# A hybrid attention and expert block on 8 cores: logit products regrouped by kind, two expert routes up front, gate weights made between dot products

## The chip, the cores and the metric

The kernel runs on the 8 cores of one Trainium2 chip, on two dies (cores 0 to 3 and 4 to 7). Every core computes 64 of the 512 tokens, and repeats for itself what it needs of all tokens. The cores exchange nothing. The metric is the device time of one execution in microseconds, that of the slowest core.

## What is computed

One layer of a block in float32, for 512 tokens of width 1024, cut to what matters:

```python
h = rms_norm(x, attn_norm)
qa, ka, va, cq, ckv, kr, gates = split(h @ w_in)
ya = diff_attention(rms_norm(qa), rms_norm(ka), va, rel_bias, lam)   # 4 heads, two maps each
ya = rms_norm(ya, da_out_norm) @ da_proj
q  = rms_norm([q_nope, rope(q_rope)])          # 8 heads, 128 + 64 columns
k  = rms_norm([k_nope, rope(kr)])              # the rope half is shared by all heads
yb = softmax(mask(q @ k.T)) @ v @ mla_proj
x  = x + (sigmoid(gates[0]) * ya + sigmoid(gates[1]) * yb) @ w_out
h2 = rms_norm(x, ffn_norm)
s1, i1 = top_k(scores[half 0], 16)             # 8 heads, 128 keys a half
s2, i2 = top_k(scores[half 1], 16)
top, pos = top_k(s1[:, None] + s2[None, :], 16)
eidx = the pair of keys as a number below 16384
gate = softmax(top)
a = gelu(sum_d h2[d] * u_table[eidx, d])
x = x + sum_k gate[k] * a[k] * v_table[eidx[k]]
```

## The kernel before

The work is written out by hand in one order for each engine; semaphores alone tie them together.

**Layout.** A core's 64 tokens stand twice on the 128 partitions. Half g of the partitions holds them for one half of the heads, maps or columns. A product into such a tile is therefore two products with 64 columns of weights each, one for each half of the output's partitions (`dest[g * OWN:(g + 1) * OWN]`).

**Weights.** SP streams all weights in the order of `STREAM` through four slots of 2 MB (`ring0` to `ring3`). It asks for the next one when PE, or whoever reads the slot, has signalled (`used`). L335 is that load.

**Logits.** `scores(a)` on PE makes tile a of eight in one of two PSUM banks. Tiles 0 to 3 are the differential maps (L465). Tiles 4 to 7 are the other attention (L470, L471): for each half g a nope product over 128 rows of `kn`, then a rope product over 64 rows of `kr_gained`, accumulated on it. Every fp32 product runs as two passes, so it leaves two records. DVE (`logits_of`, L1068 to L1072) scales the bank's content, adds the bias or the mask and takes the maximum; ACT takes the exponential (L829); PE turns the tile (`turn_probs`, L485 and L486). `scores(a)` waits until DVE has scaled tile a - 2. The order on PE is tiles 4 and 5, two turnings, tile 6, eight transpositions of the latent keys, tile 7; then the products of the weights with x (L624) alternate with turnings. The later products read weights from the ring and are mostly L403.

**Queries and keys of the experts.** After h2, four rounds k: PE makes the query product of round k (L403), ACT copies it to SBUF with a scale (`query_out`, L785), PE transposes it, ACT copies that, PE multiplies it with the keys, ACT copies the scores (`score_outs`).

**Routing.** `route(k)` on DVE finds the 16 best of each half (`top16`, L1272 to L1280), the 16 best pairs (L1296 and the same again), subtracts the best (L1299, `shifted`), finds the expert numbers (L1302 to L1312, `numbered`), waits for ACT's exponential (`pick_exps(k)`, L1003, `pick_exp`) and makes the gate weights: sum, reciprocal, product and a product with an identity that gives 16 diagonal matrices (L1316 to L1320, `gated`).

**Units.** There are 64 units, 16 a round. For unit i, POOL gathers 128 rows of 1024 floats of u by the numbers of the round (0.52 MB), and of v (both L383); both use eight places each, in what were the four ring slots. POOL's order is u of unit i, then v of unit i - 4. From unit 8 on, u waits for dot product i - 7 (`dotted`), v for PE's sum of unit i - 8. DVE makes the dot product (L1332), ACT the gelu (L1017) and the diagonal matrix with the unit's weight (L785, `weighed`), PE multiplies it with the row of v and sums in one bank (L775). Route 0 stands ahead of the units. Routes 1, 2 and 3 stand ahead of dot products 0, 8 and 22:

```python
for i in range(UNITS):
    if i in ROUTED_AT:
        route(ROUTED_AT[i])
    dve.wait_ge(u_in[i % DEEP], 16 * (i // DEEP + 1))
```

ACT has `pick_exps(0)` between its copies of rounds 1 and 2, and the others ahead of gelu 0, 8 and 22. Exponential and gelu need different tables; ACT loads one (ACT_TABLE_LOAD) where the function changes.

Of the kernel before, what the change touches and what calls it, by code (L numbers as in the profile page):

```python
# [27 lines left out]
OWN = T // CORES  # L28
# [13 lines left out]
KEYS, TOPK, PEER_HEADS = 128, 16, 8  # L42
# [7 lines left out]
DIAGS = 8  # L50
LOG_EXP_TABLES = "natural_log_exp_and_others"

ROUTED_AT = {0: 1, 8: 2, 22: 3}


G_ATTN, G_DAQ, G_DAK, G_DAOUT, G_QLAT, G_KVLAT, G_MQN, G_MQR, G_MKN, G_MKR, G_LAM, G_COLS = (
# [48 lines left out]
def program(nc, dram, out):  # L105
# [5 lines left out]
    def sem(name):  # L111
        return nc.alloc_semaphore(name)
# [91 lines left out]
    def expert_rows(table, k):  # L204
# [19 lines left out]
    k_mm, k_sq, k_out, ks_mm, k_mean, k_guess, k_inv, ckv_done = (sem(n) for n in (  # L224
        "k_mm", "k_sq", "k_out", "ks_mm", "k_mean", "k_guess", "k_inv", "ckv_done"))
# [52 lines left out]
    DA_TILES, TILES = DA_HEADS, DA_HEADS + PAIRS  # L278
# [5 lines left out]
    K_CKV, K_ROPE, K_NOPE = 2 * DA_HEADS, 2 * DA_HEADS + RC, 2 * DA_HEADS + RC + 1  # L284
# [3 lines left out]
    def square_no(k):  # L288

        return k if k < K_ROPE else k - 1  # L290
# [26 lines left out]
    with stack, nc.Block() as block:  # L317
# [77 lines left out]
        def _(pe):  # L395
# [61 lines left out]
            def scores(a):  # L457
                dest = bank[a % 2]
                if a >= 2:
                    pe.wait_ge(scaled, a - 1)  # L460
                for g in range(2):
                    part = dest[g * OWN:(g + 1) * OWN, :]
                    own = slice(g * OWN, (g + 1) * OWN)
                    if a < DA_TILES:
                        last = mm(part, qaT[:, a, own], ka[:, 2 * a + g, :], start=True, stop=True)  # L465
                    else:
                        j = a - DA_TILES
                        if g == 0:
                            pe.wait_ge(k_out, square_no(K_NOPE + 2 * j + 1) + 1)
                        mm(part, qnT[:, j, own], kn[:, 2 * j + g, :], start=True, stop=False)  # L470
                        last = mm(part, qrT[:, j, own], kr_gained[:], start=False, stop=True)  # L471
                last.then_inc(scored, 1)

# [140 lines left out]
            for pair in range(DC // 2):  # L614
# [5 lines left out]
                dest = bank[G_BANKS[pair]]  # L620
# [160 lines left out]
        def _(act):  # L781
# [166 lines left out]
            for pair in range(DC // 2):  # L948
                a = DA_TILES + pair
# [30 lines left out]
            for half in range(2):  # L980
                cols = slice(half * 256, (half + 1) * 256)
# [8 lines left out]
            def query_out(k):  # L990
                act.wait_ge(pq_mm, k + 1)
                copy(pq[:, k * 256:(k + 1) * 256], bank[PQ_BANKS[k]][:, 0:256], small[:, 6:7]).then_inc(pq_out, 1)

            def score_outs(k):
                act.wait_ge(pqT_mm, k + 1)
                copy(pqT[:, k * 256:(k + 1) * 256], bank[5][:, 0:256]).then_inc(pqT_out, 1)
                if k >= 1:
                    act.wait_ge(score_mm, k + 1)
                    copy(score[:, k * 256:(k + 1) * 256], bank[SCORE_BANKS[k]][:, 0:256]).then_inc(score_out, 1)

            def pick_exps(k):
                act.wait_ge(shifted, k + 1)
                nc.scalar.activation(pick[:, 2, k], pick[:, 2, k], ACT.Exp).then_inc(pick_exp, 1)  # L1003
# [3 lines left out]
            for k in range(1, ROUNDS):  # L1007
                query_out(k)
                score_outs(k)
                if k == 1:  # L1010
                    pick_exps(0)

            for i in range(UNITS):
                if i in ROUTED_AT:
                    pick_exps(ROUTED_AT[i])
                act.wait_ge(dotted, i + 1)
                nc.scalar.activation(gelu[:, i:i + 1], dots[:, i:i + 1], ACT.Gelu, scale=small[:, 6:7]).then_inc(gelued, 1)  # L1017
                act.wait_ge(gelued, i + 1)
                act.wait_ge(gated, i // TOPK + 1)
                if i >= DIAGS:  # L1020
                    act.wait_ge(summed, i - DIAGS + 1)
                copy(weighted_eye[:, i % DIAGS, :], gate_eyes[i // TOPK // 2][:, i // TOPK % 2, i % TOPK, :], gelu[:, i:i + 1]
                     ).then_inc(weighed, 1)

        @block.vector
        def _(dve):
# [223 lines left out]
            parts = [slice(half * 256, (half + 1) * 256) for half in range(2)]  # L1250
# [34 lines left out]
            def route(k):  # L1285
# [5 lines left out]
                else:  # L1291
# [19 lines left out]
                cols = slice(k * TOPK, (k + 1) * TOPK)  # L1311
                v.scalar_tensor_tensor(chosen[:, cols], pick[:, 0, k], float(KEYS), pick[:, 1, k], ALU.mult, ALU.add  # L1312
                                       ).then_inc(numbered, 1)

                dve.wait_ge(pick_exp, k + 1)
                chain(v.tensor_reduce(gate_sum[:, k:k + 1], pick[:, 2, k], AX_X, ALU.add))  # L1316
                chain(v.reciprocal(gate_sum[:, k:k + 1], gate_sum[:, k:k + 1]))
# [3 lines left out]
                                gate[:, cols].unsqueeze(2).to_broadcast(eyes), ALU.mult).then_inc(gated, 1)  # L1321

            route(0)
            dve.wait_ge(h2_spread, 1)

            for i in range(UNITS):
# [3 lines that stand above are left out]
                if i >= 1:  # L1330
                    dve.wait_ge(dotted, i)
                v.tensor_tensor_reduce(product, expert_rows(0, i % DEEP), h2_rows, 1.0, 0.0, ALU.mult,  # L1332
                                       ALU.add, dots[:, i:i + 1]).then_inc(dotted, 1)
            dve.wait_ge(summed, UNITS)
            v.tensor_tensor(merged, x2, bank[7], ALU.add).then_inc(finished, 1)

# [114 lines left out]
```

## Time and profile before

| | us |
|---|---|
| three timed runs, median | 471.44 |
| lowest and highest | 471.42, 472.0 |
| the profiled execution, its own time | 471.21 |
| span of its slowest core (core 3) | 469.3 |
| spans of all cores | 449.9 to 469.3 |
| busy on core 3: PE, DVE, ACT, POOL | 340.1, 211.6, 145.7, 144.2 |
| mean GB/s of core 3 over the span | 266 |

The profile is that of the slowest core unless another is named. The span runs from the first to the last instruction; the own time has 1.9 us more around it. PE is TensorE's matmuls, PEld its weight loads, DVE VectorE, ACT ScalarE, POOL GpSimd, SPq the queue of SP. A number like 128*64 128x512 in a PE row is rows*columns of the weights and the shape of the data that moves. The bracket at the end of a row is the time for which the engine was idle before it, and who ended that; "remote" stands where no event in the profile does. DMA share is the mean busy share of the core's 16 DMA engines.

### The profile page before, as it was taken

What the parts mean: (1) busy time and instruction counts of PE and PEld (TensorE: products, weight loads), DVE (VectorE), ACT (ScalarE), POOL (GpSimd) and SP (SyncE); (2) the same over time, 40 slices, a digit from 0 to 9 for tenths busy, and PEclk for the clock granted to TensorE, in tenths of its full rate; (3) what the DMA queues carried; (4) which work ended last, traced back from release to release, by engine and by line L of the source; (5) the groups of instructions that cost most, each with busy time, mean ns of one, the idle gap of its engine ahead of it and who ended that gap; (6) DMA issues with size and microseconds to landing.
All of it is one profiled execution on the core that took longest, in us unless ns stands there. A gap on an engine that the chain in (4) does not pass through costs nothing.

```text
span 469.3 us, 4419 instructions; the slowest of 8 cores (449.9 to 469.3 us)
## 1 busy us (share of the span) xinstructions
PE 340.1 (72%) x1550; PEld 161.9 (34%) x1550; DVE 211.6 (45%) x439; ACT 145.7 (31%) x330; POOL 144.2 (31%) x153
## 2 busy tenths in 40 slices
PE   0799999999899999998882353444566545656566
PEld 0376677766355367665451100100101100101111
DVE  2941542233757640021295473954773334344351
ACT  3441742452559232150220341332132111221220
POOL 2971000000000000000027173476375666655420
PEclk9999999999799999999998575665555565555567
DMA  8999969654962741679969699599999999999992
GB/s 219 288 343 305 293 176 271 213 182 148 299 200 68 290 180 43 233 285 319 328 242 303 222 288 362 172 301 335 329 334 332 342 304 310 322 328 310 334 388 118
DMA packets 24600, 125.06 MB, mean 266 GB/s; under 512 B 2783, under 2 KB 2911, under 8 KB 21124
## 3 DMA queue, kind: packets, MB, share of 16 engines
q0 software_dynamic: 18720, 68.17, 44.2%
q1 hardware_dynamic: 5420, 55.39, 36.8%
q10 hardware_dynamic: 440, 1.24, 0.9%
q8 instruction: 12, 0.20, 0.2%
q14 instruction: 8, 0.07, 0.1%
HBM read 124.52 MB, written 0.27 MB: 266 GB/s over the span
## 4 chain that ended last, share of the span: by engine, by line
PE 40%; DMA 26%; POOL 12%; DVE 8%; issue 6%; another core or an unknown queue 5%; ACT 1%; SPq 0%; POOLq 0%; DVEq 0%; ACTq 0%
DMA ring<-in_v,chosen 11%; PE wide_bank L403 11%; PE wide_bank L425 8%; POOL ring L383 7%; DMA ring<-in_u,chosen 7%; DMA ring<-in_w 6%; DVE region_c L1332 3%; PE wide_bank L624 3%; PE wide_bank L432 3%; PE wide_bank L775 2%; POOL x_sum L365 2%; POOL x_sq L363 2%; DMA ring<-in_xT 2%; PE wide_bank L471 2%
## 5 line engine op out<-in xcount | busy, mean ns | idle before, releaser
L775 PE MATMUL wide_bank<-ring,region_c 128*64 128x512 f32 x256 | 112.8, 981 | 90.0 <-issue 40.7
L383 POOL DMA_INDIRECT ring<-in_u,chosen x64 | 60.2, 940 | 246.9 <-DVE chosen L1312 205.8
L1332 DVE CUSTOM_DVE_ANT_0 region_c<-ring,wide_bank 128x1024 f32<-128x1024 f32 x64 | 78.1, 1221 | 82.8 <-issue 41.8
L775 PEld LDWEIGHTS wide_bank<-ring,region_c 128*64 128x64 f32 x256 | 19.9, 192 | 182.3 <-issue 145.1
L425 PE MATMUL wide_bank<-x_part,w_part 128*128 128x512 f32 x264 | 66.5, 404 | 15.7 <-DVE x_part L1107 14.4
L383 POOL DMA_INDIRECT ring<-in_v,chosen x64 | 60.0, 938 | 48.9 <-PE wide_bank L775 18.8
L425 PEld LDWEIGHTS wide_bank<-x_part,w_part 128*128 128x128 f32 x264 | 48.9, 191 | 31.4 <-issue 14.3
L1017 ACT ACTIVATE region_b<-region_b,small 128x1 f32<-128x1 f32 x64 | 18.9, 295 | 126.9 <-DVE region_b L1332 77.5
L1033 DVE TENSOR_TENSOR w_part<-ring,w_part 128x1024 fp32r<-128x1024 f32 x11 | 15.6, 1419 | 44.5 <-ACT w_part L785 44.3
L403 PE MATMUL wide_bank<-ring,region_b 128*64 128x256 f32 x256 | 29.6, 381 | 2.3 <-DMA ring<-in_w 2.2
L403 PEld LDWEIGHTS wide_bank<-ring,region_b 128*64 128x64 f32 x256 | 17.8, 137 | 12.5 <-DMA ring<-in_w 2.7
L403 PE MATMUL wide_bank<-ring,hoT 128*64 128x256 f32 x192 | 21.9, 381 | 0.0
L813 ACT ACTIVATE squares<-wide_bank 128x512 f32<-128x512 f32 x18 | 10.7, 593 | 32.6 <-PE wide_bank L425 24.1
L785 ACT ACTIVATE w_part<-ring 128x1024 fp32r<-128x1024 f32 x11 | 11.6, 1058 | 18.2 <-DMA ring<-in_w 18.2
L403 PEld LDWEIGHTS wide_bank<-ring,hoT 128*64 128x64 f32 x192 | 13.5, 137 | 8.7 <-issue 2.6
L432 PE MATMUL wide_bank<-ckv_part,uk_part 128*128 128x512 f32 x48 | 14.0, 438 | 2.3 <-issue 2.3
L624 PE MATMUL wide_bank<-weightT,ring 128*128 128x256 f32 x64 | 14.5, 379 | 0.0
L1107 DVE SCALAR_TENSOR_TENSOR x_part<-ring,consts,x_part 128x512 fp32r<-128x512 f32 x8 | 11.8, 1536 | 1.5 <-ACT x_part L785 1.5
L624 PEld LDWEIGHTS wide_bank<-weightT,ring 128*128 128x128 f32 x64 | 11.8, 190 | 1.4
L432 PEld LDWEIGHTS wide_bank<-ckv_part,uk_part 128*128 128x128 f32 x48 | 9.4, 206 | 8.2 <-issue 5.6
L725 PE MATMUL wide_bank<-consts,region_a 128*128 128x128 f32 x8 | 2.0, 334 | 13.8 <-ACT region_a L785 13.8
L1236 DVE TENSOR_TENSOR logits<-wide_bank,rtotal 128x512 f32<-128x512 f32 x1 | 0.7, 691 | 24.8 <-PE wide_bank L649 24.8
(235 smaller groups left out, 387.1 us busy)
## 6 DMA issues: line engine op xcount, KB each, us to landing
ring<-in_w SPq DMA_DIRECT2D x18, 2048.0 KB, 14.6
ring<-in_w SPq DMA_DIRECT2D x2, 1536.0 KB, 9.9
ring<-in_w SPq DMA_DIRECT2D x2, 1152.0 KB, 7.8
ring<-in_w SPq DMA_DIRECT2D x4, 512.0 KB, 11.5
ring<-in_xT SPq DMA_DIRECT2D x4, 512.0 KB, 9.8
ring<-in_xtok SPq DMA_DIRECT2D x1, 2048.0 KB, 10.4
region_a<-in_w SPq DMA_DIRECT2D x1, 2048.0 KB, 7.5
bias<-by_distance POOLq DMA_DIRECT2D x2, 512.0 KB, 19.2
```

Of the source, the lines that this page charges most:

```text
L383: nc.gpsimd.indirect_dma_start(expert_rows(table, i % DEEP), None, dram["uv"[table]][:, :], bass.IndirectOffsetOnAxis(ap=chosen[:, i:i + 1 ...
L403: ins = mm(dest[g * OWN:(g + 1) * OWN, col:col + width], left(c, g), right[:, c, g * width:(g + 1) * width], start=(first and c == order[0 ...
L425: last = mm(dest, w_part[k % 2][a][:, c * P:(c + 1) * P], x_part[b][:, c, :], start=(c == 0 and n == 0), stop=(c == DC - 1 and n == 2))
L432: last = mm(dest, uk_part[a][:, c, col:col + P], ckv_part[b][c], start=(c == 0 and n == 0), stop=(c == RC - 1 and n == 2))
L624: last = mm(dest[:, k * 256:(k + 1) * 256], x_tok[:, b, c * P:(c + 1) * P], weightT[:, b, :], start=(b == 0), stop=(b == TB - 1))
L775: last = mm(bank[7][g * OWN:(g + 1) * OWN, :], weighted_eye[:, i % DIAGS, :], expert_rows(1, i % DEEP)[:, g * HALF:(g + 1) * HALF], start= ...
L785: return nc.scalar.activation(dest, source, ACT.Copy, scale=scale)
L813: nc.scalar.activation(squares[:, n % 4, :], source, ACT.Square).then_inc(k_sq, 1)
L1017: nc.scalar.activation(gelu[:, i:i + 1], dots[:, i:i + 1], ACT.Gelu, scale=small[:, 6:7]).then_inc(gelued, 1)
L1033: v.tensor_tensor(w_part[k % 2][1][:], key_weights(k), w_part[k % 2][0][:].bitcast(F32), ALU.subtract).then_inc(w_lo, 1)
L1107: v.scalar_tensor_tensor(x_part[1][:, c, :], ring[0][:, c * T:(c + 1) * T], gain(G_ATTN + c), x_part[0][:, c, :].bitcast(F32), ALU.mult, A ...
L1332: v.tensor_tensor_reduce(product, expert_rows(0, i % DEEP), h2_rows, 1.0, 0.0, ALU.mult, ALU.add, dots[:, i:i + 1]).then_inc(dotted, 1)
```

## The change

Three edits. In `scores`, a tile of the second attention makes both nope products and then both rope products. On DVE, `route(0)` and `route(1)` both stand ahead of the wait for `h2_spread` and the units; the gate weights are taken out of `route` and made by `gates_of(k)`, behind dot products 0, 3, 11 and 25. On ACT, the exponentials of rounds 0 and 1 stand behind all copies of the four rounds, and those of rounds 2 and 3 ahead of gelu 9 and 23.

```diff
-ROUTED_AT = {0: 1, 8: 2, 22: 3}
+ROUTED_AT = {8: 2, 22: 3}
+GATED_AT = {0: 0, 3: 1, 11: 2, 25: 3}
...
-                for g in range(2):
-                    part = dest[g * OWN:(g + 1) * OWN, :]
-                    own = slice(g * OWN, (g + 1) * OWN)
-                    if a < DA_TILES:
+                parts = [(dest[g * OWN:(g + 1) * OWN, :], slice(g * OWN, (g + 1) * OWN)) for g in range(2)]
+                if a < DA_TILES:
+                    for g, (part, own) in enumerate(parts):
                         last = mm(part, qaT[:, a, own], ka[:, 2 * a + g, :], start=True, stop=True)
-                    else:
-                        j = a - DA_TILES
-                        if g == 0:
-                            pe.wait_ge(k_out, square_no(K_NOPE + 2 * j + 1) + 1)
+                else:
+                    j = a - DA_TILES
+                    pe.wait_ge(k_out, square_no(K_NOPE + 2 * j + 1) + 1)
+                    for g, (part, own) in enumerate(parts):
                         mm(part, qnT[:, j, own], kn[:, 2 * j + g, :], start=True, stop=False)
+                    for part, own in parts:
                         last = mm(part, qrT[:, j, own], kr_gained[:], start=False, stop=True)
                 last.then_inc(scored, 1)
...
             for k in range(1, ROUNDS):
                 query_out(k)
                 score_outs(k)
-                if k == 1:
-                    pick_exps(0)
+            pick_exps(0)
+            pick_exps(1)
 
             for i in range(UNITS):
-                if i in ROUTED_AT:
-                    pick_exps(ROUTED_AT[i])
+                if i - 1 in ROUTED_AT:
+                    pick_exps(ROUTED_AT[i - 1])
...
+            def gates_of(k):
+
+                cols = slice(k * TOPK, (k + 1) * TOPK)
                 dve.wait_ge(pick_exp, k + 1)
...
             route(0)
+            route(1)
             dve.wait_ge(h2_spread, 1)
...
                                        ALU.add, dots[:, i:i + 1]).then_inc(dotted, 1)
+                if i in GATED_AT:
+                    gates_of(GATED_AT[i])
```

How the order changes. On PE, tiles 4 and 5 of the logits (qnT is the nope side of the queries, kr_gained the rope keys), before:

```order
L449 MATMUL wide_bank<-squares,ones 64x512 x2
L470 MATMUL wide_bank<-region_a,qnT 64x512
L471 MATMUL wide_bank<-kr_gained,qrT 64x512
L470 MATMUL wide_bank<-region_a,qnT 64x512
L471 MATMUL wide_bank<-kr_gained,qrT 64x512
```

and of the change:

```order
L450 MATMUL wide_bank<-squares,ones 64x512 x2
L470 MATMUL wide_bank<-region_a,qnT 64x512 x2
L472 MATMUL wide_bank<-kr_gained,qrT 64x512 x2
L470 MATMUL wide_bank<-region_a,qnT 64x512 x2
L472 MATMUL wide_bank<-kr_gained,qrT 64x512 x2
```

The four products of a tile stand in two pairs of equal shape; none is added or removed.

On DVE, from the numbers of round 1 to the first dot product, and now to the second (chosen are the numbers, squares the diagonal matrices; ISA is the dot product), before:

```order
L1312 SCALAR_TENSOR_TENSOR chosen<-region_b 128x16 [waits dve_inner]
L1316 TENSOR_REDUCE gate_sum<-region_b 128x1 [waits pick_exp]
L1317 RECIPROCAL gate_sum<-gate_sum 128x1 [waits dve_inner]
L1318 TENSOR_SCALAR region_b<-region_b,gate_sum 128x16 [waits dve_inner]
L1320 TENSOR_TENSOR squares<-consts,region_b 128x1024 [waits dve_inner]
L1332 ISA region_c,region_b<-ring,wide_bank 128x1024 [waits u_in0]
```

and of the change:

```order
L1313 SCALAR_TENSOR_TENSOR chosen<-region_b 128x16 [waits dve_inner]
L1337 ISA region_c,region_b<-ring,wide_bank 128x1024 [waits u_in0,h2_spread]
L1337 ISA region_b 128x1
L1320 TENSOR_REDUCE gate_sum<-region_b 128x1 [waits pick_exp]
L1321 RECIPROCAL gate_sum<-gate_sum 128x1 [waits dve_inner]
L1322 TENSOR_SCALAR region_b<-region_b,gate_sum 128x16 [waits dve_inner]
L1324 TENSOR_TENSOR squares<-consts,region_b 128x1024 [waits dve_inner]
L1337 ISA region_c,region_b<-ring,wide_bank 128x1024 [waits dotted,u_in1]
```

The first dot product stands ahead of the wait for ACT's exponential, the second behind it.

On ACT, from the last copy of scores to the first gelu, before:

```order
L785 ACTIVATE region_a<-wide_bank,small 128x256 [waits pq_mm]
L785 ACTIVATE region_a<-wide_bank 128x256 [waits pqT_mm]
L785 ACTIVATE region_a<-wide_bank 128x256 [waits score_mm]
L1003 ACTIVATE region_b<-region_b 128x16 [waits shifted]
L1017 ACT_TABLE_LOAD
```

and of the change:

```order
L786 ACTIVATE region_a<-wide_bank,small 128x256 [waits pq_mm]
L786 ACTIVATE region_a<-wide_bank 128x256 [waits pqT_mm]
L786 ACTIVATE region_a<-wide_bank 128x256 [waits score_mm]
L1004 ACTIVATE region_b<-region_b 128x16 [waits shifted] x2
L1018 ACT_TABLE_LOAD
```

The exponential of round 0, which stood ahead of the copies of round 2, is now the first of the two behind the copies of round 3.

## Rows read from the trace of the kernel before

**Rows 1.** Span and mean granted TensorE clock of the slowest core of each die

```profile
core 3: 469.3 us, clock 0.792
...
core 7: 457.0 us, clock 0.791
```

**Rows 2.** Stretches of core 3: length, busy time by engine, PEclk, DMA share, GB/s

```profile
148.00:169.00 21.00, 21.00 (x71) 6.99 (x69) 13.14 (x28) 9.28 (x20) 0.00 (x0) 1.00 0.55 201
...
264.00:271.00 7.00, 3.26 (x10) 0.99 (x12) 6.46 (x11) 3.13 (x7) 2.95 (x4) 0.53 0.28 62
...
295.00:301.00 6.00, 2.73 (x8) 0.71 (x8) 5.53 (x9) 1.93 (x6) 2.18 (x3) 0.50 0.18 41
301.00:458.00 157.00, 90.55 (x198) 15.45 (x196) 73.36 (x142) 36.08 (x107) 91.50 (x98) 0.54 0.99 328
```

**Rows 3.** The same view of core 5, on the other die

```profile
248.00:264.00 16.00, 6.51 (x14) 1.29 (x16) 11.99 (x23) 5.17 (x16) 12.48 (x14) 0.50 1.00 331
264.00:290.00 26.00, 16.04 (x36) 2.50 (x32) 19.73 (x52) 7.97 (x20) 18.05 (x19) 0.58 0.99 331
```

**Rows 4.** Timeline of PE at the logits: start, us, line, tiles, form

```profile
149.11 1.08 PE L449 MATMUL wide_bank<-squares,ones 128*64 128x512 f32 x4
150.02 1.02 PE L470 MATMUL wide_bank<-region_a,qnT 128*64 128x512 f32 x2
150.97 1.07 PE L471 MATMUL wide_bank<-kr_gained,qrT 64*64 64x512 f32 x2
151.97 1.07 PE L470 MATMUL wide_bank<-region_a,qnT 128*64 128x512 f32 x2
...
157.98 2.05 PE L485 MATMUL wide_bank<-diag,logits 128*128 128x128 f32 x16
...
168.99 0.66 PE L486 MATMUL wide_bank<-consts,logits 128*128 128x128 f32 x4
```

**Rows 5.** Timeline of DVE at the logits; in brackets the idle time before

```profile
154.99 0.75 DVE L1068 SCALAR_TENSOR_TENSOR logits<-wide_bank,factor,region_c 128x512 f32<-128x512 f32 x1
...
164.07 0.75 DVE L1068 SCALAR_TENSOR_TENSOR logits<-wide_bank,factor,region_c 128x512 f32<-128x512 f32 x1 [3.12 <-PE wide_bank L471]
```

**Rows 6.** Timeline of all engines where the gathers begin

```profile
245.54 3.62 PE L403 MATMUL wide_bank<-ring,region_b 128*64 128x256 f32 x32
...
260.56 0.47 ACT L785 ACTIVATE region_a<-wide_bank,small 128x256 f32<-128x256 f32 x1 [14.42 <-remote]
...
263.94 0.17 DVE L1316 TENSOR_REDUCE gate_sum<-region_b 128x1 f32<-128x16 f32 x1 [10.82 <-ACT region_b L1003]
...
265.75 1.21 DVE L1332 CUSTOM_DVE_ANT_0 region_c<-ring,wide_bank 128x1024 f32<-128x1024 f32 x1
...
267.12 1.22 DVE L1332 CUSTOM_DVE_ANT_0 region_c<-ring,wide_bank 128x1024 f32<-128x1024 f32 x1
267.24 0.93 POOL L383 DMA_INDIRECT ring<-in_u,chosen  x1 [10.13 <-DVE region_b L1332]
...
268.44 0.94 POOL L383 DMA_INDIRECT ring<-in_v,chosen  x1 [0.27 <-issue]
```

**Rows 7.** Timeline of all engines around the third routing

```profile
277.31 1.28 ACT L1003 ACT_TABLE_LOAD   x1
...
282.63 0.18 DVE L1295 CAST top_f<-top_i 128x32 f32<-128x32 uint32 x1 [3.15 <-remote]
...
290.64 0.43 DVE L1278 MAX8 best<-region_a 128x8 f32<-128x256 f32 x1 [1.69 <-remote]
...
294.39 0.17 DVE L1312 SCALAR_TENSOR_TENSOR chosen<-region_b 128x16 uint32<-128x16 f32 x1
...
296.29 1.22 DVE L1332 CUSTOM_DVE_ANT_0 region_c<-ring,wide_bank 128x1024 f32<-128x1024 f32 x1
```

**Rows 8.** Waits of the queue of SP: who for whom, us, times, longest

```profile
SPq L335 <- PE wide_bank L403: 93.4, 15, 13.7
```

## The prediction, made before the changed kernel ran

> **What bounds the kernel now.** I began with the view of the cores. The slowest is core 3 with a span of 469.3 us; the slowest of the other die is core 7 with 457.0, at the same clock (0.792 and 0.791) [rows 1]. The sum below is made for core 3, against its own execution (471.21 us). The three timed runs have their median at 471.44, so I add 0.2 at the end.
>
> Next the busy time by stretches. From 148 to 169 us PE is busy 21.00 of 21.00 us while the DMA engines have a share of 0.55: PE alone paces the logits. From 301 to 458 the DMA share is 0.99 at 328 GB/s: there the expert rows are gathered as fast as they come. In between, core 3 has two holes: 264 to 271 with a share of 0.28, and 295 to 301 with 0.18 [rows 2]. Core 5, on the other die, has none: 1.00 and 0.99 over the same part of its program [rows 3]. So a microsecond of PE before the first gather moves everything behind it, a microsecond of DVE or ACT while gathers are queued moves nothing, and a microsecond in a hole moves the end of core 3.
>
> Does the weight stream let PE's gain through? The queue of SP waited 93.4 us, 15 times, for PE's products to free a slot [rows 8]: the loads are issued by PE's progress, so they start earlier with it.
>
> **Part 1, the logit products.** A tile has four fp32 products (nope and rope, for each half of the output's partitions). Now they stand nope, rope, nope, rope, and the starts are 150.02, 150.97, 151.97: 0.95 and 1.00 us each, no two at once [rows 4]. Just ahead of them stand two products of equal shape for the two halves (the sums of squares, L449): both passes of both together take 150.02 - 149.11 = 0.91 us [rows 4]. The two halves use different columns of the array and run side by side when they are neighbours of one shape. The change makes such neighbours of the nope pair and of the rope pair. A tile costs 4 x 0.99 = 3.95 now and, at 0.95 to 1.00 a pair, 1.95 then: 2.0 saved. Four tiles: **-8.0 us**. Bounds: with 0.91 a pair, -8.5; if the 64x64 rope products do not run side by side (the trace has no such pair), only the nope half is saved, 4 x 1.0 = -4.0. I take 8.0, since the nearest pair row differs only in the rows used.
>
> What would be late next: the third tile reuses the bank of the first and needs the first tile's scaling, which ends at 154.99 + 0.75 = 155.74 [rows 5]. PE would get there at 150.02 + 2 x 1.95 + 2.05 for the turnings between (L485, x16 [rows 4]) = 155.97. That just fits. For the third tile DVE had been idle 3.12 us waiting for PE [rows 5], so it has room to keep up; the next stage begins at 161 instead of 168.99 [rows 4]. A wait of some tenths here is inside the bounds.
>
> **Part 2, both routes up front.** Leaving the gate weights out of the first route lets the second one start earlier by the gate work, about 1.8 us (263.94 to 265.75 [rows 6]). Its numbers are needed only by the 17th gather, so this is worth nothing. Nor is the h2 wait's new place.
>
> The point is the wait of DVE for ACT's exponentials. On core 3 PE's fourth query product starts at 245.54 and takes 3.62 us, but the ACT copy behind it starts at 260.56, after 14.42 us that the profile puts down to something unknown [rows 6]. The exponentials stand behind that copy, DVE waits 10.82 us for the second of them, and the first dot product starts at 265.75, the second at 267.12; POOL, which had waited 10.13 us for a freed slot, then goes on [rows 6]. After the change the first dot product stands ahead of that wait, one costs 267.12 - 265.75 = 1.37 us. Behind the wait stand seven dot products then instead of eight: **-1.4 us**. But the gate work of the first round, which was done before the wait, now lies behind it too: **+1.8 us**. Both first exponentials now stand behind the late copy; the second one did before, so the wait ends at the same point.
>
> The early dot product frees a slot: one more row of u and the row of v behind it can be asked for, 2 x 0.52 MB / 328 GB/s = 3.2 us of transfers inside the first hole. I count them at nothing. They are the same transfers, taken from the next burst, which then runs dry 3.2 us sooner, and the end of the second hole is set by DVE (route, then dot product), not by transfers. Between both ends (0 and -3.2) I take 0, because of that second hole.
>
> **Part 3, gate work of the last two rounds between dot products.** In round three the gate work lies between the instruction that makes the numbers (294.39 + 0.17) and the dot product at 296.29 [rows 7], 1.7 us in the second hole. It moves behind four dot products. POOL issues a gather every 1.20 us (267.24, 268.44 [rows 6]) and needs a dot product only for every second one, so dot products at 1.37 us are ahead of it and the later 1.7 us are covered. It comes off the hole: **-1.7 us**. Parts 2 and 3 together: -1.4 + 1.8 - 1.7 = **-1.3 us**. For the last round all lies under a DMA share of 0.99 [rows 2]: 0.
>
> The exponentials of these rounds now come after the next gelu. One table load takes 1.28 us and was hidden in the route [rows 7]; now two of them and the exponential, about 2.8 us, delay one gated unit. The gather that needs this unit is some ten issues away, so 0; if it were paid in both rounds, +5.6. The Trainium skill (ScalarE: Activation LUTs, "What ACT_TABLE_LOAD costs") puts each switch at about 2.66 us with its drain. By that estimate the delay is some 5.5 us a round, still under those ten issues of 1.2 us.
>
> **Sum.** -8.0 - 1.3 = -9.3 on 471.2, or 461.9; with 0.2 for the median **462.1 us**.
>
> **Rivals.**
> A. The rope products do not run side by side: -4.0 - 1.3, 466.1 us. For it: no such pair in the trace. Against: the two use the same columns and partitions of the output as the pair that does. By the Trainium skill (TensorEngine Tiling, "Key Properties") a change of tiling mode drains the array, and tiles of one mode are independent; by that it would not occur. Chance 0.12.
> B. The unknown stalls follow POOL's bursts. In the third route DVE has waits for something unknown (3.15 us at 282.63, the last 1.69 at 290.64 [rows 7]); core 5 shows no hole. If such stalls end a few us after POOL's last issue, then the second burst, shorter by the two gathers moved into the first (2.4 us of issuing), releases DVE 2.4 us sooner and the first burst's release is 1.2 us later: -1.2 more, 460.9; if they shrink with it, up to -3.2, 458.9. Chance 0.17.
> C. The stalls of this die do not come at all in the new order: core 3 falls to about the level of the other die's slowest, 457.0 - 8, with 2 for what lies around the span: 451. Nothing in the change removes their cause. Chance 0.03.
> D. Slower. POOL and DVE now work at the same time during the first burst, and a stall like the first (260.56 - 245.54 - 3.62 = 11.4 us [rows 6]) comes once more, in the gate work or the dot products behind it: +11.4 - 9.3 = +2.1, 473.5 us. It decides from 10.2 us of additional stall on. Against it: DVE ran its second route through the first burst already. Chance 0.04.
> E. The nope and rope halves stay serial, as if each product drained the array: only -1.3, 470.1. Against: the row of the pair. Chance 0.04.
>
> **The numbers.** The forecast has 0.60, with its own range of 460 to 464 (bounds -8.5 to -7, and 1 us on the holes). A, B and the forecast hold 0.89 together; 458.5 to 467 covers them. A measurement of this kernel can tell about 0.2%, 1 us, from no change. Faster: the forecast, A, B, C, E, 0.94 after a little for what I have not thought of; same 0.02; slower 0.04.
>
> **What would show it.** Right: on PE the nope lines and rope lines of a tile in fours, about 1 us each, and the products after the logits start near 161; POOL's first gather 8 us earlier; two more gathers issued before the first hole; ACT's copy still late on die 0; the table load after the first gelu of a round. Wrong: rope products 2 us a tile (A); hole two ends more than 12 us earlier (B); ACT's copy of the fourth query without a long wait on core 3 (C); a new wait of DVE of over 10 us (D). Another slowest core than core 3 would also break the sum.

## The result and the profile after

The changed kernel took 457.79 us (median of 4 runs, 457.18 to 461.66), the kernel before on the same chip 471.72 (471.42 to 474.32): ratio 0.9714, interval 0.9666 to 0.9761. The medians differ by 13.9 us where 9.3 were forecast (by the ratio it is 13.5), and 457.79 is 0.7 us below the range's lower end. Two later comparisons gave 0.9727 (0.9649 to 0.9806) and 0.9755 (0.9719 to 0.9791), by the ratio 12.9 and 11.5 us less. Some executions of these kernels are slower, many of them with one die at a lower granted clock (one of the kernel before took 501.34 us, with die 0 at 0.70 to 0.72); all ratios and means over timed runs leave such executions out.

The cores in the profiled execution: the slowest is still core 3, 13.3 us shorter than in [rows 1]; core 7 lost 5.5. In the four timed runs the slowest is core 3, 1, 6 and 3.

```profile
core 3: 456.0 us, clock 0.787
...
core 7: 451.5 us, clock 0.788
```

PE at the logits of core 3, as in [rows 4]. L470 are now two nope products, L472 two rope products:

```profile
145.64 1.08 PE L450 MATMUL wide_bank<-squares,ones 128*64 128x512 f32 x4
146.55 1.03 PE L470 MATMUL wide_bank<-region_a,qnT 128*64 128x512 f32 x4
147.51 1.08 PE L472 MATMUL wide_bank<-kr_gained,qrT 64*64 64x512 f32 x4
148.52 1.08 PE L470 MATMUL wide_bank<-region_a,qnT 128*64 128x512 f32 x4
149.53 1.08 PE L472 MATMUL wide_bank<-kr_gained,qrT 64*64 64x512 f32 x4
150.53 2.05 PE L486 MATMUL wide_bank<-diag,logits 128*128 128x128 f32 x16
...
152.51 1.08 PE L470 MATMUL wide_bank<-region_a,qnT 128*64 128x512 f32 x4
...
157.57 0.66 PE L487 MATMUL wide_bank<-consts,logits 128*128 128x128 f32 x4
```

Two products now take what one took: starts 0.96 and 1.01 us apart for a pair, 1.97 and 2.01 us a tile. From the first nope product to the stage behind the logits it is 157.57 - 146.55 = 11.02 us, before 168.99 - 150.02 = 18.97: 7.95 saved. The third tile (152.51) begins as soon as the turnings end. This stage began 3.5 us earlier than in the profile before. That is no work of the change: it began at 142.7 to 150.0 on the eight cores before, 142.7 to 146.6 after, and again at 149.8 on two cores of an experiment (`e8_late_gates_in_route`).

So core 3's 13.3 us are made up of 3.5 by the late start of this stage in the profile before, 7.3 from there to the first gather (242.66 - 150.02 = 92.64 us before, 231.87 - 146.55 = 85.32 now), and 2.5 from the first gather to the end (226.6 before, 224.1 now). The change itself accounts for 9.8 of them.

The stretches of core 3 that answer to [rows 2], with the same columns:

```profile
255.00:262.00 7.00, 5.08 (x12) 1.39 (x14) 6.57 (x12) 3.47 (x9) 3.35 (x4) 0.50 0.58 200
281.00:287.00 6.00, 2.20 (x6) 0.52 (x8) 5.46 (x13) 4.31 (x9) 2.92 (x4) 0.50 0.63 214
...
287.00:445.00 158.00, 94.84 (x198) 16.21 (x198) 74.06 (x142) 36.15 (x108) 91.81 (x97) 0.52 0.99 322
```

Both holes, stretches in which the transfers run dry, are still there, and both are about half filled. The shares of 0.28 and 0.18 mean 7 x 0.72 = 5.0 and 6 x 0.82 = 4.9 us without transfers before; now it is 7 x 0.42 = 2.9 and 6 x 0.37 = 2.2. That is 4.8 us less idle time, where the sum had 1.3: **a step of the sum failed here**. Only 2.5 us of it reach the end of core 3. The long stretch behind the holes ran at 322 GB/s, before at 328, and by these two rates (an estimate) the same bytes took 158 x (1 - 322/328) = 2.9 us more.

The first hole, timeline of all engines, as in [rows 6]:

```profile
231.87 1.03 POOL L384 DMA_INDIRECT ring<-in_u,chosen  x1 [194.38 <-DVE chosen L1313]
...
240.46 1.22 DVE L1337 CUSTOM_DVE_ANT_0 region_c<-ring,wide_bank 128x1024 f32<-128x1024 f32 x1
...
251.16 0.47 ACT L786 ACTIVATE region_a<-wide_bank,small 128x256 f32<-128x256 f32 x1 [15.80 <-remote]
251.39 0.93 POOL L384 DMA_INDIRECT ring<-in_v,chosen  x1 [3.76 <-remote]
...
254.53 0.17 DVE L1320 TENSOR_REDUCE gate_sum<-region_b 128x1 f32<-128x16 f32 x1 [12.84 <-ACT region_b L1004]
...
256.34 1.22 DVE L1337 CUSTOM_DVE_ANT_0 region_c<-ring,wide_bank 128x1024 f32<-128x1024 f32 x1
...
257.84 0.93 POOL L384 DMA_INDIRECT ring<-in_u,chosen  x1 [5.51 <-DVE region_b L1337]
```

The first dot product starts at 240.46, ahead of the wait; the late copy is still late (15.80 us idle, before 14.42). POOL issues one gather more than before ahead of the hole, 13 and not 12. The row of v behind it (251.39) waited 3.76 us: by `gather` the fifth to eighth row of v need the fourth query product, so POOL waits for the same late signal as ACT, and both go on together. The second dot product comes 24.5 us after the first gather, before 24.5 too (242.66 to 267.12).

The third routing, as in [rows 7]:

```profile
275.46 0.09 DVE L1277 MATCH_VALUE_LOAD region_a<-best,region_a 128x8 f32 x1 [1.69 <-remote]
...
281.15 0.17 DVE L1313 SCALAR_TENSOR_TENSOR chosen<-region_b 128x16 uint32<-128x16 f32 x1
281.27 1.22 DVE L1337 CUSTOM_DVE_ANT_0 region_c<-ring,wide_bank 128x1024 f32<-128x1024 f32 x1
...
283.23 1.28 ACT L1004 ACT_TABLE_LOAD   x1
283.27 0.93 POOL L384 DMA_INDIRECT ring<-in_u,chosen  x1 [8.27 <-DVE region_b L1337]
...
284.52 0.22 ACT L1004 ACTIVATE region_b<-region_b 128x16 f32<-128x16 f32 x1
284.75 1.28 ACT L1018 ACT_TABLE_LOAD   x1
```

The dot product follows the numbers with no gate work between (0.12 us; before 1.90). But from the first instruction of the route (267.3) to its last (281.3) it now takes 14.0 us, before 18.1 (276.5 to 294.6). The same instructions take 9.1 on core 7 of the other die, where they never wait.

### The profile page after: what moved, and what is told of

The parts are those of the page before. It is cut to its first block, busy times and chain, and to the rows that moved or that the text cites. A ratio compares the mean times of both kernels' runs of the same rounds, so it can differ in the third digit from the quotient of the medians.

```text
span 456.0 us, 4419 instructions; the slowest of 8 cores (444.9 to 456.0 us)
## 1 busy us (share of the span) xinstructions
PE 333.4 (73%) x1550; PEld 160.8 (35%) x1550; DVE 211.9 (46%) x439; ACT 145.0 (32%) x330; POOL 146.5 (32%) x153
## 4 chain that ended last, share of the span: by engine, by line
PE 39%; DMA 21%; POOL 19%; issue 7%; another core or an unknown queue 6%; DVE 5%; ACT 1%; SPq 0%; POOLq 0%; DVEq 0%; ACTq 0%
POOL ring L384 14%; DMA ring<-in_v,chosen 13%; PE wide_bank L404 11%; PE wide_bank L426 9%; DMA ring<-in_w 6%; PE wide_bank L625 3%; PE wide_bank L433 3%; PE wide_bank L776 2%; POOL x_sum L366 2%; POOL x_sq L364 2%; DVE region_c L1337 2%; DMA ring<-in_xT 2%; PE wide_bank L450 2%; PE wide_bank L633 2%
## 5 line engine op out<-in xcount | busy, mean ns | idle before, releaser
L776 PE MATMUL wide_bank<-ring,region_c 128*64 128x512 f32 x256 | 116.6, 1018 | 82.2 <-DMA ring<-in_v,chosen 39.6
L776 PEld LDWEIGHTS wide_bank<-ring,region_c 128*64 128x64 f32 x256 | 21.1, 199 | 177.3 <-issue 146.3
L426 PE MATMUL wide_bank<-x_part,w_part 128*128 128x512 f32 x264 | 67.0, 407 | 15.2 <-DVE x_part L1108 14.3
L1034 DVE TENSOR_TENSOR w_part<-ring,w_part 128x1024 fp32r<-128x1024 f32 x11 | 15.6, 1421 | 44.2 <-ACT w_part L786 44.0
L814 ACT ACTIVATE squares<-wide_bank 128x512 f32<-128x512 f32 x18 | 10.7, 592 | 29.8 <-PE wide_bank L426 24.5
L404 PEld LDWEIGHTS wide_bank<-ring,hoT 128*64 128x64 f32 x192 | 13.5, 137 | 8.7 <-issue 2.6
L433 PE MATMUL wide_bank<-ckv_part,uk_part 128*128 128x512 f32 x48 | 12.7, 407 | 1.9 <-issue 1.9
L726 PE MATMUL wide_bank<-consts,region_a 128*128 128x128 f32 x8 | 2.0, 334 | 15.2 <-ACT region_a L786 15.2
L1108 DVE SCALAR_TENSOR_TENSOR x_part<-ring,consts,x_part 128x512 fp32r<-128x512 f32 x8 | 12.4, 1616 | 0.0
L625 PEld LDWEIGHTS wide_bank<-weightT,ring 128*128 128x128 f32 x64 | 11.9, 190 | 1.4
L786 ACT ACTIVATE region_c<-squares,region_b 128x64 f32<-128x64 f32 x32 | 11.1, 348 | 2.7 <-remote 1.4
L786 ACT ACTIVATE region_c<-late_eyes,region_b 128x64 f32<-128x64 f32 x32 | 11.1, 348 | 1.0
```

The source lines that it names most:

```text
L404: ins = mm(dest[g * OWN:(g + 1) * OWN, col:col + width], left(c, g), right[:, c, g * width:(g + 1) * width], start=(first and c == order[0 ...
L426: last = mm(dest, w_part[k % 2][a][:, c * P:(c + 1) * P], x_part[b][:, c, :], start=(c == 0 and n == 0), stop=(c == DC - 1 and n == 2))
L433: last = mm(dest, uk_part[a][:, c, col:col + P], ckv_part[b][c], start=(c == 0 and n == 0), stop=(c == RC - 1 and n == 2))
L625: last = mm(dest[:, k * 256:(k + 1) * 256], x_tok[:, b, c * P:(c + 1) * P], weightT[:, b, :], start=(b == 0), stop=(b == TB - 1))
L776: last = mm(bank[7][g * OWN:(g + 1) * OWN, :], weighted_eye[:, i % DIAGS, :], expert_rows(1, i % DEEP)[:, g * HALF:(g + 1) * HALF], start= ...
L786: return nc.scalar.activation(dest, source, ACT.Copy, scale=scale)
```

## The experiments

The kernels were timed in three groups (e1 to e4, e5 to e8, e9 to e12), each on one chip and against its own runs of the kernel before. "Late die" is the die whose ACT copy comes late: die 0 in the profiles of before and after and on the chip of the first and third group (chip 2), die 1 on that of the second (chip 6). Times first; "us" is (ratio - 1) x the median before on that chip (469.96, 471.89, 469.55).

| run | what it is | ratio, interval | us |
|---|---|---|---|
| e1_logits_only | only the logit part | 0.9831, 0.9779 to 0.9883 | -7.9 |
| e2_routing_only | all but the logit part | 0.9933, 0.9902 to 0.9965 | -3.1 |
| e3_gather_after_queries | gathers held | 0.9869, 0.9788 to 0.9950 | -6.2 |
| e4_gates_behind_eight | gates later | 0.9683, 0.9630 to 0.9737 | -14.9 |
| e5_same_as_change | the change | 0.9727, 0.9649 to 0.9806 | -12.9 |
| e6_gates_ahead_of_dots | first dot product back | 0.9756, 0.9702 to 0.9811 | -11.5 |
| e7_third_route_at_six | shorter second burst | 0.9797, 0.9739 to 0.9856 | -9.6 |
| e8_late_gates_in_route | part 3 undone | 0.9807, 0.9738 to 0.9876 | -9.1 |
| e9_logits_again | as e1 | 0.9832, 0.9782 to 0.9882 | -7.9 |
| e10_routing_again | as e2 | 0.9957, 0.9928 to 0.9986 | -2.0 |
| e11_change_again | the change | 0.9755, 0.9719 to 0.9791 | -11.5 |
| e12_gates_behind_eight_again | as e4 | 0.9735, 0.9688 to 0.9783 | -12.4 |

Then what the traces say of the gathers. Each number is the mean of the late die's four cores in the profiled execution: the idle time of ACT before its copy of the fourth query, the length of the third route, the start of dot product 8 counted from the first gather, and the DMA time left idle from 12 to 80 us after the first gather (1 minus the DMA share, summed over slices of 1 us).

| run | copy late | third route | dot 8 | DMA idle |
|---|---|---|---|---|
| before | 13.4 | 17.5 | 52.2 | 8.7 |
| e1, e9 (logits alone) | 13.5, 13.6 | 17.3, 17.0 | 51.9, 51.7 | 8.7, 8.5 |
| e2, e10 (routing alone) | 15.4, 15.4 | 13.5, 13.5 | 48.5, 48.5 | 5.5, 5.3 |
| after, e5, e11 (the change) | 15.4, 15.4, 15.4 | 13.5, 13.3, 13.7 | 48.4, 48.2, 48.6 | 5.1, 5.0, 5.5 |
| e6 | 14.0 | 14.1 | 49.2 | 6.1 |
| e7 | 15.2 | 10.0 | 44.8 | 6.7 |
| e8 | 15.4 | 13.4 | 50.2 | 8.9 |
| e4, e12 | 15.4, 15.4 | 12.3, 10.6 | 39.5, 37.2 | 0.9, 0.7 |

On the other die the third route lasts 9.0 to 9.2 us in every run of this table, and the idle time is 0.6 to 1.1. e3 stands apart and is told below.

### The parts alone: e1, e2, and e9 to e11

e1 takes everything back but `scores`; e2 takes only `scores` back:

```diff
+                for g in range(2):
+                    part = dest[g * OWN:(g + 1) * OWN, :]
...
+                        if g == 0:
+                            pe.wait_ge(k_out, square_no(K_NOPE + 2 * j + 1) + 1)
```

> The kernel before with the logit products regrouped and nothing else. My theory (pairs of equal shape run side by side, 4 tiles x 2.0 us, all of it ahead of the first gather): the eight last `scored` tiles end 8 us earlier against their start, and the time falls by 8.0 us, to 463.5, with the same holes in the transfers on die 0. Rival (the extra gain of the change lies here too, because a shift of the stage also changes core 3's later stalls): 458 to 460.

> The kernel before with the changes of routes, gate weights and exponentials and the old order of the logit products. My sum gave -1.3 us, 470.2. Rival B (the stalls of die 0 follow POOL's bursts, so the second burst's stall on DVE shrinks by 4 us): -5 to -6 us, 466. If core 3's earlier start of the logits (3.5 us in the profile after) was only the luck of that execution, the sum of this gain and that of e1 falls short of the 13.9 us of the change by about 3.

> The logit products alone, beside the routing alone and the whole change on one chip. As in the first measurement, -7.9 us against before. Sizing of the parts: if the two parts simply add, this one and the routing alone make up the whole change.

> The routing alone. If it is worth the same by itself as on top of the logits: -3.1 us as measured, and the whole change -11.0 us. If it is worth more on top of the logits (the comparisons so far: -13.5 and -12.9 for the whole), -3.1 here and -13 for the whole. If the first measurement was low: -5 here.

> The whole change. Additive: -11.0 us (ratio 0.9765). More than the sum: -13 us (0.972).

The logits alone gave -7.9 us twice, against a forecast of -8.0, and left the gathers as they were (17.3 and 8.7 in the table). The routing alone gave -3.1 and -2.0, against -1.3 in my sum and -5 to -6 by the burst theory as the expectation of e2 priced it, so neither price was met; its DMA idle time falls from 8.7 to 5.4 us. From the first gather to the end the late die's cores take 226.8 us on the mean of the three profiles with the old routing (before, e1, e9) and 224.5 on that of the five with the new (after, e2, e5, e10, e11), 2.3 less. In the third group, the means over the runs of the four cores of a die are: late die 463.8 before, 455.9 logits, 461.4 routing, 452.6 both; other die 456.5, 448.5, 456.6, 449.2. So the logits are worth 8 us on every core; the routing is worth 2.4 alone and 3.3 on top of the logits on the late die, and on the other it makes the cores 0.1 and 0.7 longer. The parts' sum on that chip is -9.9, the whole measured -11.5 with an interval of 1.7 either way: that they simply add is not excluded. Why the first comparison showed -13.9 (-13.5 by the ratio) is not explained by a part. The changed kernel was no faster there than in the third group (median 457.79 and 458.43, late die's mean 452.8 and 452.6); the kernel before was slower (471.72 and 469.55).

### Does POOL's burst make the copy late? e3

The first eight gathers of each table wait for all four query products, which PE has done before ACT copies:

```diff
-                    pool.wait_ge(pq_mm, 2 * table + i // 4 + 1)
+                    pool.wait_ge(pq_mm, ROUNDS)
```

> The changed kernel, but POOL holds its first gather until PE's fourth query product is signalled (6.5 us later on core 3). If the late signal (12.7 us on core 3, ACT idle 15.8 us ahead of its copy) is caused by POOL's burst, ACT's copy of the fourth query comes within 6 us of the third on all cores of die 0, the first hole in the transfers vanishes, and the time stays within 3 us of 457.8. If it has another cause (PE's own code, place in the program), the stall stays, the gathers start 17 us later than now, and the time is 465 or more.

Core 3, timelines of ACT and of POOL, then a stretch as in [rows 2]:

```profile
233.11 0.47 ACT L786 ACTIVATE region_a<-wide_bank,small 128x256 f32<-128x256 f32 x1 [3.71 <-PE wide_bank L404]
```

```profile
233.94 1.03 POOL L384 DMA_INDIRECT ring<-in_u,chosen  x1 [197.41 <-PE wide_bank L404]
```

```profile
246.00:262.00 16.00, 8.09 (x18) 1.52 (x20) 8.91 (x26) 2.84 (x9) 12.49 (x14) 0.50 1.00 315
```

With no gather ahead of it the copy waits 3.71 us instead of 15.80, for PE and for nothing unknown; 3.1 to 3.7 on all of die 0. The first hole is gone (share 1.00). So the copy is late because gathers were issued ahead of it. The third route, which still runs beside a burst, lasts 17.4 us on die 0 (mean). The forecast of the time missed: 464.8 us, where within 3 us of 457.8 was expected. The mean first gather comes at 235.6 on die 0 and 237.9 on die 1 (after: 229.0 and 228.7), so both dies start 6.6 and 9.2 us later, where only the late one has 4.2 us of idle time to win (5.1 to 0.9).

Is it the issuing or the transfers? Core 3, as in [rows 2], in the kernel before:

```profile
257.11:260.56 3.45, 0.00 (x0) 0.00 (x0) 0.00 (x0) 0.00 (x1) 0.01 (x1) 0.50 0.99 340
290.70:294.50 3.80, 0.00 (x0) 0.00 (x0) 3.56 (x12) 1.50 (x2) 0.00 (x0) 0.50 0.99 404
```

and in the changed kernel:

```profile
247.63:251.16 3.53, 0.00 (x0) 0.00 (x0) 0.00 (x0) 0.00 (x1) 0.00 (x0) 0.50 1.02 316
```

The first and the third row run from POOL's last gather of the burst to ACT's copy: the copy comes 3.45 and 3.53 us after POOL has stopped (0.2 to 3.6 on the late cores of all profiles but e3's). A share over 1 comes about because a packet counts where it starts. The second row lies behind the last wait of the third route (290.64, [rows 7]). The transfers still have a share of 0.99, POOL issues nothing, and DVE works 3.56 of 3.80 us without such a wait. So transfers at full share are not enough to make the signals late; in these rows the lateness ends some microseconds after POOL has stopped.

### How long a burst lies over the route: e6 and e7

e6 puts round 0's gate work ahead of dot product 0, so that no dot product stands before the wait; e7 puts the third route ahead of dot product 6:

```diff
-GATED_AT = {0: 0, 3: 1, 11: 2, 25: 3}
+GATED_AT = {3: 1, 11: 2, 25: 3}
...
             dve.wait_ge(h2_spread, 1)
+            gates_of(0)
```

```diff
-ROUTED_AT = {8: 2, 22: 3}
+ROUTED_AT = {6: 2, 22: 3}
```

> Round 0's gate work goes ahead of dot product 0 again, all else as the change. So DVE makes no dot product before it waits for the late exponential, and POOL issues two gathers less in its first burst and two more in its second. Stalls follow POOL's bursts: the third route of die 0 lasts 17 to 18 us again instead of 13 to 14, the second hole comes back, and the time is 3 to 5 us above the changed kernel beside it. Forecast (stalls have a length of their own): the third route stays at 13 to 14 us, only the one dot product moves behind the wait: +1.4 us.

> The third route goes ahead of dot product 6 instead of 8, so POOL's second burst, which the dot products before the route release, is four gathers shorter (10 instead of 14, 4.8 us of issuing). Stalls follow POOL's bursts: the third route of die 0 lasts 9 to 11 us instead of 13 to 14; as fewer transfers are queued when it begins, the hole itself may stay: -2 to +1 us against the changed kernel. Stalls of the route's own length: it lasts 13 to 14 us as before and only begins 2.7 us sooner, with 3 to 6 us less of transfers queued over it: 0 to +3 us.

I read for each late core how long POOL kept issuing after the route had begun. Before, and with the logits alone, it is 8.8 to 9.6 us and the route lasts 15.6 to 18.6; in the change (after, e5, e11) 6.8 to 7.2 and 11.3 to 15.1; in e7 4.7 to 4.9 and 9.0 to 11.0. Core 4 of e7, timelines of POOL and DVE:

```profile
262.53 0.93 POOL L384 DMA_INDIRECT ring<-in_v,chosen  x1 [0.31 <-issue]
```

```profile
257.64 0.48 DVE L1273 MAX8 top<-region_a 128x8 f32<-128x128 f32 x2
...
266.45 0.17 DVE L1313 SCALAR_TENSOR_TENSOR chosen<-region_b 128x16 uint32<-128x16 f32 x1
```

POOL stops 4.9 us into the route, and the route takes 9.0 us, as on the undisturbed die. That is what the burst theory gave (9 to 11) and the fixed stall did not (13 to 14). e6 went against the theory as I had stated it: 17 to 18 us, and the route lasted 11.9 to 15.5, mean 14.1. The rival expectation, 13 to 14 us and +1.4 us of time, comes closer in both (-11.5 against -12.9 is +1.4). What follows is an explanation found afterwards. The second burst did get its two gathers back, but round 1's gate work now lies between the dot products that release them, so POOL is further along when the route begins: it issues for 8.0 to 8.4 us over it, not 8.8 to 9.6. That the route is then 0.8 us longer than in e5 (14.1 against 13.3) fits, but is small beside the spread of the cores. The first hole is deeper than in the change (idle 4.7 us against 2.9 between 12 and 35 us from the first gather), the second shallower (1.4 against 2.2). Net, the early dot product is worth 1.1 us of idle time, which I had counted at nothing. The times, with intervals that overlap, cannot tell that.

e7 is no faster than the change although its route is 3.3 us shorter (-9.6 against -12.9, with intervals that overlap): four gathers fewer are queued when the route begins, and the idle time is 6.7 us, not 5.0.

### Part 3 undone: e8

```diff
-GATED_AT = {0: 0, 3: 1, 11: 2, 25: 3}
+GATED_AT = {0: 0, 3: 1}
...
                     route(ROUTED_AT[i])
+                    gates_of(ROUTED_AT[i])
```

ACT's exponential moves ahead of gelu 8 and 22 with it.

> Rounds two and three make their gate weights inside the route again, ahead of dot products 8 and 22, with ACT's exponential ahead of gelu 8 and 22. Forecast: the 1.7 us of gate work in the second hole come back, +1.7 us. Rival: the change's gain among the gathers comes from the shorter second burst alone; what is left of the second hole (0 to 2 us of DMA time) hides most of the gate work: 0 to +0.7 us. If ACT's exponential comes late too, up to +4.

Core 7 (late die), DVE between the numbers of round 2 and dot product 8, and the stretch behind:

```profile
285.74 0.17 DVE L1313 SCALAR_TENSOR_TENSOR chosen<-region_b 128x16 uint32<-128x16 f32 x1
285.83 0.16 DVE L1320 TENSOR_REDUCE gate_sum<-region_b 128x1 f32<-128x16 f32 x1
...
286.49 1.22 DVE L1324 TENSOR_TENSOR late_eyes<-consts,region_b 128x1024 f32<-128x1024 f32 x1
287.63 1.21 DVE L1338 CUSTOM_DVE_ANT_0 region_c<-ring,wide_bank 128x1024 f32<-128x1024 f32 x1
```

```profile
287.00:293.00 6.00, 3.38 (x8) 0.90 (x10) 5.54 (x9) 1.93 (x6) 2.80 (x3) 0.50 0.24 57
```

The dot product comes 1.89 us after the numbers, and the mean start of dot product 8 is 1.9 us later than in e5: the forecast's 1.7 was about right on DVE. The table says 8.9 against 5.0 us idle, but 1.0 of that lies ahead of dot product 8, where both kernels are the same; 2.8 belong to the second hole. In time it is 3.8 us slower than the change, with intervals that overlap; the late die's mean span is 2.5 us longer (455.4 against 452.9). The rival of 0 to 0.7 us is against both rows.

### Gate work out of the burst: e4 and e12

```diff
-GATED_AT = {0: 0, 3: 1, 11: 2, 25: 3}
+GATED_AT = {7: 0, 9: 1, 11: 2, 25: 3}
```

Now eight dot products stand ahead of the wait for the late exponential.

> The changed kernel with the gate weights of rounds 0 and 1 behind dot products 7 and 9 in place of 0 and 3, so that none of the first eight dot products stands behind ACT's late exponential. Theory (hole one and hole two of die 0 are set by DVE standing behind that wait): POOL gets u rows 9 to 15 without waiting for DVE, the third route starts up to 9 us earlier on core 3, hole one is 3 us or less, hole two vanishes, and the time falls by 3 to 6 us, to 452 to 455. Rival (stalls follow the bursts, so a longer burst stalls DVE and PE as much longer): 457 to 459.

> The gate weights of rounds 0 and 1 behind dot products 7 and 9, beside the change on the same chip. The holes of the late die go, so the slowest core is set by transfers: 2 to 3 us below the change, if the first comparison (0.9683 against 0.9714 on another chip) holds; no difference, if the other die's slowest core is what remains.

Core 3 of e12: ACT, the DVE rows around the late stretch, and the stretches:

```profile
252.86 0.47 ACT L786 ACTIVATE region_a<-wide_bank,small 128x256 f32<-128x256 f32 x1 [15.75 <-remote]
```

```profile
257.93 1.22 DVE L1337 CUSTOM_DVE_ANT_0 region_c<-ring,wide_bank 128x1024 f32<-128x1024 f32 x1 [1.31 <-DMA ring<-in_u,chosen]
...
272.08 0.18 DVE L1300 TENSOR_TENSOR region_b<-best 128x16 f32<-128x16 f32 x1 [1.69 <-remote]
```

```profile
245.00:258.00 13.00, 1.81 (x10) 1.01 (x10) 6.17 (x11) 3.03 (x7) 7.39 (x9) 0.50 0.99 319
```

The copy is as late as before (15.75), since POOL's first burst again ends at the row of v that needs the fourth query product. Stalls in the route remain on this core, and almost nothing is lost: DVE now waits for transfers (1.31 us), no longer the transfers for DVE. The idle time falls from 5 to below 1 us. The late die's mean falls from 452.6 to 448.4 us in the third group, the other die's from 449.2 to 447.6; the averages of the slowest core of each die are 452.4 and 453.6, with the change 456.4 and 453.5. So the late die no longer sets the end. As the slowest core is now as often one of the other die, the time gains less: 0.9683 against the change's 0.9714 in the first comparison, 0.9735 against 0.9755 side by side. Both go the same way, and neither separates the intervals; neither the 3 to 6 us that I expected of e4 nor the 2 to 3 of e12 are shown for the metric.

The means of the third route hide two kinds of core: 14.7, 15.3 and 16.6 us on three late cores of e4 and e12, 9.0 to 9.1 on the other five. On three of these five POOL paused for 1.9 us in the route, for want of a free place. On the other two it had not. Core 0 of e12, its whole third route:

```profile
252.33:261.40 9.07, 7.46 (x28) 2.22 (x28) 8.52 (x36) 4.08 (x15) 6.93 (x8) 0.81 1.00 335
```

POOL issues eight gathers over these 9.07 us, on the late die, and DVE is busy for 8.52. So issuing over the route does not by itself make it long either; what else it takes is not shown.

## Why the prediction missed

**Part 1, -8.0: right.** -7.9 us twice. Rivals A and E fall with the rows of PE: nope pairs and rope pairs both run side by side. By the Trainium skill (TensorEngine Tiling (Array Packing), "Key Properties") a change of tiling mode drains the array and different tiles work independently. The trace agrees in its times: shapes that alternate cost 0.95 to 1.00 us each [rows 4], neighbours of one shape 0.96 to 1.01 a pair. The drain itself is in no row.

**Part 2: its terms held, two others were missing.** The first dot product stands ahead of the wait, as forecast. But "the wait ends at the same point" was off: it ends 22.7 us after the first gather, before 21.3 (254.53 - 231.87, 263.94 - 242.66), 1.4 later, and so the second dot product did not come sooner. Only one of the two gathers of the freed slot was issued ahead of the hole; the other waited for the late signal too (251.39). And "I count them at nothing", said of both, was wrong. It assumed that what goes into the first hole comes out of the second. The first hole's idle time fell by 2.1 us on core 3, and most of that was kept: against e6 the first hole gives 1.8 and the second takes back 0.8.

**Part 3, -1.7: right on DVE.** Dot product 8 comes 1.9 us later in e8.

**The step that failed is the length of the third route.** The sum let it stand at 18.1 us, as if its waits for something unknown were its own. They go with POOL's burst, and the second burst now has 14 gathers instead of 16 and begins at the same place: the route shrank to 14.0 us on core 3, from 17.5 to 13.5 on the mean. The start of dot product 8 shows it: forecast -1.3 against the first gather, measured 53.6 before and 49.4 after, -4.2, on core 3 (-1.3 of DVE's work, +1.4 for the later wait, -4.0 for the route, and -0.3 left), -3.8 on the mean. That was rival B, "the unknown stalls follow POOL's bursts", priced at -1.2 more and up to -3.2. Its mechanism is the one that the traces bear out, as far as they go (e7 for it, e6 and two cores of e12 not as stated), and it had a chance of 0.17. The start of dot product 8, -2.5 to -2.9 beyond the sum, lies between its two prices; the time of the late die, 1.1 to 2.0 beyond the sum, is nearer the lower. Its sign, hole two over more than 12 us earlier, came (296.29 to 281.27, 15.0), but 3.5 of that are the late start before. The stall of the first hole grew, which B had too: ACT's wait for its copy is 2.0 us longer on the mean.

**C and D fall.** The copy is late on all cores of the late die, and the gate work and dot products behind it show no new wait. The two table loads (283.23 and 284.75) take 1.28 us each. Both loads and the exponential take 2.8 us (283.23 to 286.03), as forecast. The Trainium skill (ScalarE: Activation LUTs, "What ACT_TABLE_LOAD costs") has 1283 ns for the load, which these rows show, and 1380 ns more for a drain, which they don't: the exponential starts 0.01 us after the first load.

**The sum.** Forecast -9.3. On the late die the mean core gained 11.2 us in the third group: 7.9 and 3.3. With 3.3 in place of 1.3 the forecast would have been 460.2. What the first comparison shows beyond it, 2.4 us, stays open. Neither the missing 2.0 nor these 2.4 alone would have carried the time below 458.5, and 11.5 and 12.9 less, as in the later comparisons, would be 459.9 and 458.5. The interval was 0.4 to 0.8% either way in the three comparisons of the change, not the 0.2% that I gave it. That core 3's stage began late in the profiled execution before and not in that after accounts for 3.5 us of its 13.3, and such a late start falls on one core or another in either kernel. I took one core of one execution for the bound without asking how much of its lead was its own.

## What to carry to other kernels

Do not put a wait that the profile puts down to nothing known into a sum as a constant: look what another engine does during it, on this die and on the other, and price the case in which its length follows that. A wait can be left in place and made harmless by giving the engine behind it work that keeps the bounding resource fed (e12). Two products that use different columns of the array should be neighbours of one shape; accumulation order need not be the order of the loops.

## What the hardware showed

Beside a burst of indirect gathers from POOL (one each 1.2 us), waits of ACT and DVE on other engines' signals, and DVE's on its own, end late on one die: 10.8 to 15.9 us idle for ACT, where 3.1 to 3.7 are enough with the gathers held. On the other die it was 3.1 to 3.9 us on almost every core, at most 6.5. Which die it is differs by chip: die 0 in the first and third group, die 1 in the second, in the same program. Between kernels the mean route grows with how long POOL issues over it (4.8 us: 10.0; 7.0: 13.3 to 13.7; 8.2: 14.1; 9.2: 17.0 to 17.5), but on two late cores of e12 POOL issued over the whole route and it took 9.0 and 9.1 us. The late signals are not the work of transfers alone: with POOL still and the DMA share at 0.99 DVE ran without such waits for 3.8 us. Why one die and not the other, and why not those two cores, stays open.
